# Order of the first loads of a two-layer encoder: frame tile first, weight blocks in halves, cached keys transposed later

### Which function is being tuned?

```python
def attn_project(x, w_in, pos):
    h = x @ w_in                                   # 2048 -> 5120
    q, k, v, g = jnp.split(h, [ATTN_WIDTH, ATTN_WIDTH + KV_WIDTH, ATTN_WIDTH + 2 * KV_WIDTH], axis=-1)
    return partial_rope(q), partial_rope(k), v, g  # 32 query heads, 8 key heads of 64
# layer 0: every frame reads the keys and values of its chunk of 64 and the two before
y = (softmax_with_sink(q k^T / 8) v * silu(g)) @ w_out
# running streams: kk = concatenate([cache_k, k]), vv = concatenate([cache_v, v])
x = layer_norm(alpha * x + y)
# layer 1: projection + GLU -> depthwise conv of width 31 -> LayerNorm -> swish, * silu(g) -> @ w_out
x = layer_norm(alpha * x + y)
```

### What does the change do?

The first frame tile is issued ahead of the key block. Each weight block is loaded as two DMAs of eight rows of 128 (1 MB written each), with a semaphore for each half; the first group of a block waits for the first half before its first matmul and for the second before its ninth. The halves of the value block are asked for after the transposes of the third and fifth frame tiles (before, the block was asked for after the seventh), the first gate block, as before, after the seventh. The transposes of the cached keys move from behind the second value group to behind the ninth.

```diff
@@ stage_a
         tok("v", 0, i)
         if i == 1:
             flush(2)
+        if i == 8:
             pending.extend([("c", 0, 0, 0), ("c", 0, 1, 0)])
             flush(2)
@@ tensor_engine
         def group(c, blk, lhsT, rhs, cols=512):
-            if c in (0, AFTER[0], AFTER[1], AFTER[2], AFTER[3], AFTER[4], AFTER[5], AFTER[6], AFTER[7], AFTER[8]):
+            first = c in (0, AFTER[0], AFTER[1], AFTER[2], AFTER[3], AFTER[4], AFTER[5], AFTER[6], AFTER[7], AFTER[8])
+            if first:
                 pe.wait_ge(wa_ld[blk % 3], 16 * (blk // 3 + 1))
...
             for kk in range(16):
+                if first and kk == 8:
+                    pe.wait_ge(wb_ld[blk % 3], 16 * (blk // 3 + 1))
                 ins = pe.matmul(psA[c % 2][:, 0:cols], lhsT=lhsT(kk), rhs=rhs(kk), start=(kk == 0), stop=(kk == 15))
@@ gpsimd_engine
-    def load_wa(wb):
-        pool.dma_start(out=Wc[wb % 3][:], in_=wina[:, W_ORDER[wb] * 512:(W_ORDER[wb] + 1) * 512].rearrange("(k p) n -> p k n", p=128)
-                       ).then_inc(wa_ld[wb % 3], 16)
+    def load_wa(wb, half):
+
+        c0 = W_ORDER[wb] * 512
+        pool.dma_start(out=Wc[wb % 3][:, 8 * half:8 * half + 8, :],
+                       in_=wina[1024 * half:1024 * half + 1024, c0:c0 + 512].rearrange("(k p) n -> p k n", p=128)
+                       ).then_inc((wa_ld, wb_ld)[half][wb % 3], 16)
...
-        load_wa(0)
-        for p in range(3):
-            load_xb(p)
+        load_xb(0)
+        load_wa(0, 0)
+        load_wa(0, 1)
+        load_xb(1)
+        load_xb(2)
...
                 if p + 3 < 10:
                     pool.wait_ge(xT_pe, p + 1)
                     load_xb(p + 3)
-                if p + 3 == 9:
-                    load_wa(1)
-                    load_wa(2)
+                if p in (2, 4):
+                    load_wa(1, p // 2 - 1)
+                if p == 6:
+                    load_wa(2, 0)
+                    load_wa(2, 1)
...
                 if b + 3 < 10:
-                    load_wa(b + 3)
+                    load_wa(b + 3, 0)
+                    load_wa(b + 3, 1)
```

More of the change, by code:

```diff
@@ L394, in build_nc @@
     wa_ld = [sem("wa_ld%d" % i) for i in range(3)]
+    wb_ld = [sem("wb_ld%d" % i) for i in range(3)]
     wo_ld = [sem("wo_ld%d" % i) for i in range(4)]
```

### What did one profiled run look like?

How to read it: one execution, slowest core, us unless ns; L and a number is a source line. 1 busy time by engine, 2 the same in 40 slices (tenths; PEclk the granted TensorE clock), 3 DMA queues, 4 the chain that set the end, 5 groups by cost and what they waited for, 6 DMA issues and landing times.

```text
span 1273.7 us, 20873 instructions; the slowest of 8 cores (1265.5 to 1273.7 us)
## 1 busy us (share of the span) xinstructions
PE 1139.8 (89%) x7152; PEld 625.8 (49%) x7152; DVE 601.4 (47%) x1118; ACT 444.3 (35%) x919; POOL 348.1 (27%) x333
## 2 busy tenths in 40 slices
PE   1979989989899877699999999999999999459996
PEld 1534444444444433344456666666666666324442
DVE  0320137647557655387761222322223226369996
ACT  1211135345345455223232122222222222256674
POOL 1210012112122222200000344433344338024564
PEclk9999989989999988699999999999999999769998
DMA  8695792344225130884338699775677756961234
GB/s 124 113 153 79 109 126 29 47 65 58 39 39 67 20 49 1 169 223 162 133 83 135 94 135 138 117 123 90 96 104 114 117 90 113 148 195 76 109 108 165
DMA packets 104147, 132.41 MB, mean 104 GB/s; under 512 B 6414, under 2 KB 93070, under 8 KB 98990
## 3 DMA queue, kind: packets, MB, share of 16 engines
q0 software_dynamic: 66288, 69.54, 41.1%
q1 hardware_dynamic: 37756, 61.54, 16.4%
HBM read 172.03 MB, written 29.70 MB: 158 GB/s over the span
## 4 chain that ended last, share of the span: by engine, by line
PE 76%; DVE 8%; issue 6%; DMA 6%; ACT 3%; POOL 0%; DVEq 0%; SPq 0%; ACTq 0%; POOLq 0%
PE psA L597 25%; PE pC L700 10%; PE pg L717 9%; PE pa L717 9%; PE pb L717 9%; PE pc L729 5%; DMA cs<-cst 2%; PE pE L785 2%; DMA xb<-xcat 2%; DVE zt L1177 2%; PE pS L614 2%; DVE x32e L970 1%; PE pOD L632 1%; DMA ck<-ck 1%; PE psT L646 1%
## 5 line engine op out<-in xcount | busy, mean ns | idle before, releaser
L597 PE MATMUL psA<-W,B 128*128 128x512 bf16 x896 | 217.9, 402 | 4.6 <-DVE SG L1056 2.4
L597 PEld LDWEIGHTS psA<-W,B 128*128 128x128 bf16 x896 | 89.0, 103 | 119.7 <-issue 33.9
L1276 POOL TENSOR_TENSOR E<-cmask,wpolys 128x1152 bf16<-128x1152 bf16 x64 | 133.7, 2120 | 0.4
L597 PE MATMUL psA<-B,W 128*128 128x512 bf16 (+1 forms) x768 | 131.0, 326 | 2.4 <-DVE SG L1056 2.4
L717 PE MATMUL pa<-x1T,cw 128*128 128x368 bf16 (+1 forms) x768 | 125.8, 316 | 0.3 <-issue 0.3
L717 PE MATMUL pb<-x1T,cw 128*128 128x368 bf16 (+1 forms) x768 | 125.8, 316 | 0.0
L717 PE MATMUL pg<-x1T,cw 128*128 128x368 bf16 (+1 forms) x768 | 125.8, 316 | 0.0
L785 PE MATMUL pE<-Wk,G 128*128 128x512 bf16 x512 | 113.1, 383 | 3.7 <-DVE x32e L970 2.3
L1245 POOL TENSOR_TENSOR B<-og,SG 128x256 bf16<-128x256 f32 (+1 forms) x76 | 48.1, 632 | 200.4 <-DVE og L1082 166.1
L700 PE MATMUL pC<-W,B 128*128 128x512 bf16 x432 | 97.7, 384 | 2.5 <-POOL B L1245 2.5
L717 PEld LDWEIGHTS pb<-x1T,cw 128*128 128x128 bf16 x768 | 74.7, 97 | 42.2
(11 more groups left out here) (137 smaller groups left out, 1436.0 us busy)
## 6 DMA issues: line engine op xcount, KB each, us to landing
cw<-cwin POOLq DMA_DIRECT2D x16, 1536.0 KB, 18.6
W<-wina POOLq DMA_DIRECT2D x10, 2048.0 KB, 19.9
x32c<-xcat SPq DMA_DIRECT2D x9, 1024.0 KB, 6.7
x1s<-x32c SPq DMA_DIRECT2D x9, 1024.0 KB, 4.7
x32e<-x1s SPq DMA_DIRECT2D x8, 1024.0 KB, 6.0
y_p<-x32e SPq DMA_DIRECT2D x8, 1024.0 KB, 3.9
W<-waout POOLq DMA_DIRECT2D x3, 2048.0 KB, 18.5
xb<-xcat POOLq DMA_DIRECT2D x10, 512.0 KB, 6.8
```

The source lines that it names most:

```text
L597: ins = pe.matmul(psA[c % 2][:, 0:cols], lhsT=lhsT(kk), rhs=rhs(kk), start=(kk == 0), stop=(kk == 15))
L1276: pool.tensor_tensor(out=E4[k % NE][:], in0=cmask[:].unsqueeze(1).broadcast_to([128, 36, 32]), in1=wpoly[:, k, :].unsqueeze(2).broadcast_t ...
```

### What were the times without the change?

| | |
|---|---|
| median of 3 runs | 1275.16 us |
| profiled execution | 1274.75 us |
| its slowest core's span | 1273.7 us (cores 1265.5 to 1273.7) |
| TensorE matmul busy | 1139.8 us (89%) |
| VectorE, ScalarE, GpSimd busy | 601.4, 444.3, 348.1 us |
| granted TensorE clock, by core | 0.954 to 0.961 |
| TensorE's first wait, for the first frame tile | until 26.2 us |
| chain that ended last, key and value groups and other input projections (line 597) | 25% of the span |

### Faster or slower?

Run time went down by 0.74%.

| | before | after |
|---|---|---|
| median, us | 1274.6 (1272.95 to 1276.63, 4 runs) | 1265.45 (1265.07 to 1269.38, 4 runs) |
| ratio | 1 | 0.9926, 95% interval 0.9910 to 0.9943 |
| profiled execution, us | 1274.75 | 1269.38 |
| its cores' spans, us | 1265.5 to 1273.7, mean 1270.4 | 1251.5 to 1268.3, mean 1261.1 |
| first gate group starts, mean of 8 cores, us | 125.2 (123.0 to 127.0) | 116.2 (111.8 to 120.7) |

The change saves 9.2 us. The last three lines say where: the lead is 8.9 us when the value groups have ended, 9.2 us at the output projection and 9.2 us at the last stage.

The account below looks back on a forecast made before the run. TensorE was taken to set the time where the change acts. From 1275.2 us, 13.2 us for the waits and 1 us for the opening came off, 1 us for the weight loads was added: 1262 us, range 1256.5 to 1267.5 us.

Parts of the forecast that it names:

- the direction: Whole kernel: faster at a chance of 0.95, within 0.3% at 0.04, slower at 0.01.
- The waits at the turn: From keys to values: 10.1 us of TensorE waits and their slow clock go, 13.2 us in all.
- two slow value groups: After the wait for the value weights: 8.75 us where two like the key group take 7.2, 1.5 us lost.
- slow clock in the value groups behind the cached keys: The value group from 98 us on loses another 1.0 us, which the change wins back.
- The wait for the value weights: After the last key group: 2.27 us, gone because the weights, asked for earlier, land well before 77 us.
- The opening: Second frame tile's transposes start at about 29 us instead of 30.2; gain 1 us, which may be lost again.
- 2 MB of weights between the frame tiles: Weight loads among the frame tiles: tiles eight and nine have hardly any slack, so 1 us is lost.
- the DMA share of 0.47: At 40 to 45 us in the kernel before: taken to show room for the weights between the frame tiles.

### Why was the prediction right, and which step of it was too small?

The kernel became 9.2 us faster (1274.6 to 1265.45 us, ratio 0.9926, interval 0.9910 to 0.9943). **The main cause is that TensorE no longer waits for the cached keys at the turn from keys to values.** With nothing but their transposes moved behind the ninth value group, the kernel had a ratio of 0.9915 (0.9897 to 0.9932), and the first group of matmuls for the gates, which follows the value groups, started 9.8 to 11.0 us earlier than the 125.2 us of before (mean of the eight cores). The whole change started it at 116.2 us in one trace and 117.0 us in another: the other parts together took 1.6 to 2.1 us back.

- *The time, 1262 us with a range of 1256.5 to 1267.5 us, and the direction.* The measured 1265.45 us lies in the range, 3.5 us above the centre. Nearly all of that distance is one term, the last but one below.
- *The waits at the turn, for the value weights and the cached keys, are worth 13.2 us with their slow clock.* Right in size. The kernel with halves and moved transposes, but without a weight load between the frame tiles and with the key block still first, started its first gate group at 112.4 us, 12.8 us ahead of before, with 0.4 us of waiting for the value weights left. The shares within the term were read from one core, and that the total held is partly luck. This core waited 7.8 us for the cached keys, the mean of the eight is 9.1 us. The prediction counted 1.5 us for two slow value groups behind the wait for the value weights (8.75 us for 32 matmuls); of the other seven cores six took 7.07 us for them and one did not wait. And it counted 1.0 us of slow clock in the value groups behind the cached keys, where the mean is some 1.8 us: the 128 matmuls from there took 29.6 us, and 27.8 us at the full-clock rate of 3.45 us per 16.
- *The wait for the value weights goes because they are asked for earlier.* It went, but most of it goes without that. The prediction gave the split of the block into halves no worth of its own; it lets the first value group start on the first MB. Asked for as late as before, the halves cut the mean wait for the value weights from 1.7 to 2.0 us down to 0.4 us, and the gate groups came 2.4 us earlier than with the move alone.
- *The opening gives 1 us.* About right. The second tile's transposes started at a mean of 28.4 us against 29.7 us, and of two kernels that differ only in the place of the first tile the gate groups started at 111.2 and 112.4 us. The first tile itself was transposed 5.5 us earlier (means 25.7 and 20.2 us), but the second tile gained only 1.3 us, because it still landed behind the whole key block (TensorE idle 6.44 us between them on the slowest core).
- *2 MB of weights between the frame tiles cost 1 us.* This is the step that failed. The mechanism, frame tiles that land late behind the weight halves, was right, and the price was far too low: every core waited 3.0 to 5.7 us, mean 4.2 us, for one or two of the later frame tiles. With the halves of the value weights asked for after the seventh tile instead, these waits were gone and the first gate group started at 111.2 us instead of 116.2 us, the kernel taking 1262.54 us (ratio 0.9882, interval 0.9867 to 0.9896). The term is thus 5.1 us, net of the 0.5 us that the value weights are then waited for, and 5.8 us by the second trace of the whole change (117.0 us). Counted from the start of the second frame tile's transposes, which takes out the scatter of the opening, it is 5.6 and 5.8 us. It is more than the 4.2 us of waits because some of them were followed by matmuls at half clock. With 5.1 to 5.8 us in place of 1 us the prediction's sum is 1266.1 to 1266.8 us.
- *Why it was priced too low.* The prediction took the DMA share of 0.47 between 40 and 45 us in the kernel before as room. Averaged over the stretch there was room, but what counts is what stands ahead of a given tile. In the changed kernel, on its slowest core, a tile landed at 45.1 us, and then two halves and three tiles landed one after another until 68.3 us, 3.0 to 3.5 us each tile and 6.2 to 7.5 us each half. The seventh tile, issued at 41.92 us, had a half ahead of it and landed 14.2 us after its issue; before, tiles took 6.3 to 6.9 us here. TensorE was ready for it at 53.2 us (the end of the transposes ahead) and started at 56.41 us. The Trainium skill, "DMA: Bandwidth & Descriptors", section "Two DMAs through the same engine are not ordered", states that descriptors of one queue of a DMA engine start in order but are pipelined. By that rule the descriptors of a tile issued behind a half start after the half's, and the order of landing in this trace, in which the half came at 52.6 us and the tile at 56.1 us, agrees.

The measured terms, 12.8 + 1.2 - 5.1 = 8.9 us, add up to the lead of the first gate group (125.2 to 116.2 us, to rounding), but this tests nothing: each term is the step from one kernel to the next on a path from the kernel before to the changed one, so the sum must close. What can be tested is how far each term repeats, and the two traces of one kernel that exist for the move alone and for the whole change differ by 1.2 and 0.8 us.

The parts overlap, which the sum hides. With the loads changed and the transposes left in place the kernel took 1271.37 us (ratio 0.9952), the idle time ahead of the cached keys' transposes fell from 9.1 to 1.8 us as well, and the gate groups started 5.0 us earlier: most of the same wait was removed by another route, with late frame tiles (4.8 us of waits) as its price. Once the transposes are moved, the early request has nothing left to earn but the short wait for the value weights.

### What carries over to other kernels?

When a wait can be moved off by using the data later or by loading it earlier, use it later if program order allows: here the one moved line started the gate groups 9.8 to 11.0 us earlier, of 14.0 us in the best kernel measured, and the earlier load of the value weights pushed other transfers back. Before a large load is put among small periodic ones, add up what stands ahead of each small one from issue to landing; a mean DMA share below one in that stretch does not say that there is room. A semaphore for each half of a block hides the end of a load behind its own first matmuls; here that was worth some 2.4 us.

### What did the runs show of the hardware?

The clock did not follow the length of the idle time alone. In the changed kernel, core 3 and core 1 each waited about as long for a frame tile. Core 3:

```profile
62.36 0.61 PE L673 MATMUL psQ<-identb,t 128*128 128x128 bf16 x8
65.84 1.86 PE L651 MATMUL psT<-identb,xb 128*128 128x128 bf16 x16 [2.88 <-DMA xb<-xcat]
67.50 4.45 PE L602 MATMUL psA<-W,B 128*128 128x512 bf16 x16
```

Core 1:

```profile
60.16 0.61 PE L673 MATMUL psQ<-identb,t 128*128 128x128 bf16 x8
63.73 1.05 PE L651 MATMUL psT<-identb,xb 128*128 128x128 bf16 x16 [2.96 <-DMA xb<-xcat]
64.62 3.62 PE L602 MATMUL psA<-W,B 128*128 128x512 bf16 x16
```

After 2.88 us of idling the transposes took 1.86 us and the group 4.45 us; after 2.96 us they took 1.05 and 3.62 us, as in steady work. The same wait cost one core 1.6 us more than the other. The granted clock was 0.50 on core 3 from 66 to 68 us and 1.00 on core 1 from 64 to 66 us:

```profile
66.00:68.00 2.00, 2.00 (x18) 1.72 (x17) 0.00 (x0) 0.20 (x1) 0.00 (x0) 0.50 1.00 156
64.00:66.00 2.00, 2.00 (x21) 1.29 (x19) 0.00 (x0) 1.12 (x1) 0.00 (x0) 1.00 1.04 157
```

The spread is wider still ahead of the value groups in the two traces of the kernel with nothing but the moved transposes. Core 6 of the first trace, then core 4 of the second:

```profile
79.61 7.07 PE L598 MATMUL psA<-W,B 128*128 128x512 bf16 x32 [2.94 <-DMA W<-wina]
79.47 10.00 PE L598 MATMUL psA<-W,B 128*128 128x512 bf16 x32 [2.94 <-DMA W<-wina]
```

Two waits of 2.94 us before the same work: one cost nothing more, the other another 2.9 us. The Trainium skill, "TensorE: Matmul & The Clock Gate", section "What's actually happening", has the clock at one of two levels, 1.2 or 2.4 GHz, and calls 1.2 GHz the idle state. The trace agrees on the levels (granted clock 0.50 and 1.00 in the two rows above). A value between them, such as the 0.66 of the changed kernel's core 2 from 55 to 60 us, is then a mixture of the two: the clock was 0.50 from 58 to 60 us, and 0.98 again from 60 to 62 us. A wait of about 3 us must therefore be priced with a spread, from its own length to its length plus 1.6 to 2.9 us. What decided between the two is not shown.
